# Fetching part of x through ScalarE's queue, and placing mask casts and the own tokens' rows later, in a hybrid attention layer

**Trace summary.** How to read it: one execution, slowest core, us unless ns; L and a number is a source line. 1 busy time by engine, 2 the same in 40 slices (tenths; PEclk the granted TensorE clock), 3 DMA queues, 4 the chain that set the end, 5 groups by cost and what they waited for, 6 DMA issues and landing times.

```text
span 172.3 us, 3192 instructions; the slowest of 8 cores (170.5 to 172.3 us)
## 1 busy us (share of the span) xinstructions
PE 161.8 (94%) x1239; PEld 117.5 (68%) x1239; DVE 87.4 (51%) x185; ACT 68.3 (40%) x138; POOL 49.0 (28%) x44
## 2 busy tenths in 40 slices
PE   6789899999999999969999999999999999999990
PEld 6665666666766886458899887777777765546650
DVE  0342854755446409999710035995783476015412
ACT  3140531443126458513431253469655332235020
POOL 5002444331524203779933060333232000000001
PEclk9999999999999999999999999999999999999998
DMA  4999999999999998899467295033752999993001
GB/s 70 246 321 318 340 312 349 290 301 309 327 332 335 322 318 270 246 302 283 159 165 251 25 306 169 0 124 126 297 167 92 326 282 286 332 353 127 4 0 61
DMA packets 15135, 39.83 MB, mean 231 GB/s; under 512 B 3088, under 2 KB 3600, under 8 KB 15120
## 3 DMA queue, kind: packets, MB, share of 16 engines
q1 hardware_dynamic: 14832, 39.51, 72.5%
q10 hardware_dynamic: 288, 0.11, 0.4%
HBM read 39.35 MB, written 0.26 MB: 230 GB/s over the span
## 4 chain that ended last, share of the span: by engine, by line
PE 45%; issue 25%; DMA 15%; DVE 6%; SPq 5%; POOL 1%; ACT 1%; POOLq 0%; ACTq 0%
DMA selm_raw<-in_selm 9%; PE bank L894 9%; PE bank L896 8%; PE bank L895 8%; DMA xT<-in_xT 5%; SPq L299 3%; PE bank L918 3%; PE bank L1086 2%; PE bank L1004 2%; PE bank L1000 2%; PE bank L1221 2%; PE bank L1009 2%; PE bank L1195 2%; DVE B L283 2%; PE bank L1240 1%
## 5 line engine op out<-in xcount | busy, mean ns | idle before, releaser
L351 POOL TENSOR_TENSOR w_lo<-raw,w_hi 128x768 fp32r<-128x768 f32 (+2 forms) x24 | 36.1, 1511 | 54.8 <-ACT w_hi L396 54.7
L894 PE MATMUL bank<-w_hi,h_hi 128*128 128x264 f32 (+1 forms) x64 | 23.1, 360 | 1.6 <-DVE B L283 1.6
L894 PE MATMUL bank<-h_hi,w_hi 128*128 128x512 f32 x52 | 21.7, 417 | 0.0
L895 PE MATMUL bank<-w_lo,h_hi 128*128 128x264 f32 (+1 forms) x64 | 21.6, 337 | 0.0
L896 PE MATMUL bank<-w_hi,h_lo 128*128 128x264 f32 (+1 forms) x64 | 21.5, 336 | 0.0
L396 ACT ACTIVATE w_hi<-raw 128x768 fp32r<-128x768 f32 (+2 forms) x24 | 16.8, 699 | 11.0 <-DMA raw<-in_w 5.5
L896 PE MATMUL bank<-h_hi,w_lo 128*128 128x512 f32 x52 | 20.4, 393 | 0.0
L895 PE MATMUL bank<-h_lo,w_hi 128*128 128x512 f32 x52 | 20.4, 392 | 0.0
L1043 PE MATMUL bank<-raw,h_own 128*64 128x512 f32 x64 | 15.3, 600 | 0.0
L894 PEld LDWEIGHTS bank<-w_hi,h_hi 128*128 128x128 f32 x64 | 12.0, 188 | 4.5 <-DVE B L283 1.8
L513 ACT ACTIVATE pT<-bank 128x512 f32<-128x512 f32 x12 | 7.2, 597 | 19.8 <-PE bank L1221 19.8
(11 more groups left out here) (204 smaller groups left out, 260.4 us busy)
## 6 DMA issues: line engine op xcount, KB each, us to landing
raw<-in_ada SPq DMA_DIRECT2D x16, 512.0 KB, 13.2
raw<-in_wq SPq DMA_DIRECT2D x8, 512.0 KB, 15.6
raw<-in_gate SPq DMA_DIRECT2D x8, 512.0 KB, 3.9
raw<-in_wz SPq DMA_DIRECT2D x8, 512.0 KB, 7.2
raw<-in_wo SPq DMA_DIRECT2D x8, 512.0 KB, 8.8
raw<-in_w SPq DMA_DIRECT2D x8, 384.0 KB, 13.3
raw<-in_w2nd SPq DMA_DIRECT2D x8, 260.0 KB, 6.9
raw<-in_fv SPq DMA_DIRECT2D x8, 256.0 KB, 4.8
```

The costliest lines, as they stand in the source:

```text
L351: pool.tensor_tensor(w_lo[:, s, 0:w], raw[:, UNIT[u] % NRAW, 0:w], w_hi[:, s, 0:w].bitcast(F32), ALU.subtract).then_inc(split_done, 1)
L894: pe.matmul(dst, l_hi, r_hi, start=start, stop=False)
L895: pe.matmul(dst, l_hi, r_lo, start=False, stop=False)
```

**Timings so far.**

| what | value |
|---|---|
| time, median of 3 runs | 176.07 us (174.99 to 176.54) |
| time of the profiled execution | 174.12 us |
| span of the profiled execution, slowest core | 172.3 us |
| spans of the 8 cores | 170.5 to 172.3 us |
| mean granted TensorE clock of the cores | 0.982 to 1.000 |
| TensorE matmul busy | 161.8 us (94%) |
| VectorE, ScalarE, GpSimd busy | 87.4, 68.3, 49.0 us |
| DMA | 39.83 MB, mean 231 GB/s |

**Reference program.**

```python
def rms_norm(x, g):
    xf = x.astype(jnp.float32)
    y = xf * lax.rsqrt(jnp.mean(xf * xf, axis=-1, keepdims=True) + RMS_EPS)
    return y.astype(x.dtype) * g
...
def fox_attention(q, k, v, log_f):
    b, h, s, d = q.shape
    scale = d ** -0.5
    cum = jnp.cumsum(log_f.astype(jnp.float32), axis=-1)
    kpos = jnp.arange(s)

    def block(i):
        q0 = i * Q_BLOCK
        qb = lax.dynamic_slice_in_dim(q, q0, Q_BLOCK, axis=2)
        cb = lax.dynamic_slice_in_dim(cum, q0, Q_BLOCK, axis=2)
        tq = q0 + jnp.arange(Q_BLOCK)
        logits = (jnp.einsum('bhqd,bhkd->bhqk', qb, k, preferred_element_type=jnp.float32) * scale
                  + cb[..., :, None] - cum[..., None, :])
        p = masked_softmax(logits, kpos[None, :] <= tq[:, None])
        return jnp.einsum('bhqk,bhkd->bhqd', p.astype(v.dtype), v)

    o = lax.map(block, jnp.arange(s // Q_BLOCK))
    return o.transpose(1, 2, 0, 3, 4).reshape(b, h, s, d)
...
def hybrid_layer(x, c, g_pre, g_post, w_ada, b_ada, w_in, b_forget, w_cmp_k1, w_cmp_k2,
                 w_cmp_v1, w_cmp_v2, pe_cmp_k, pe_cmp_v, w_out, cos, sin):
    b, s, _ = x.shape
    shift, scale, gate = jnp.split(jax.nn.silu(c) @ w_ada + b_ada, 3, axis=-1)
    h = rms_norm(x, g_pre) * (1.0 + scale[:, None, :]) + shift[:, None, :]
    proj = h @ w_in
    offsets = [int(o) for o in np.cumsum(IN_SPLITS)[:-1]]
    (fq, fk, fv, ff, fz, nq, kc, vc, ks, vs, kw, vw, ng, nz) = jnp.split(proj, offsets, axis=-1)

    def heads(t, n):
        return t.reshape(b, s, n, HEAD_DIM).transpose(0, 2, 1, 3)

    log_f = jax.nn.log_sigmoid((ff + b_forget).astype(jnp.float32)).transpose(0, 2, 1)
    o_fox = fox_attention(heads(fq, FOX_HEADS), heads(fk, FOX_HEADS), heads(fv, FOX_HEADS), log_f)
    y_fox = o_fox.transpose(0, 2, 1, 3).reshape(b, s, FOX_WIDTH) * jax.nn.silu(fz)

    q_n = apply_rope(heads(nq, NSA_HEADS), cos, sin).reshape(b, NSA_KV_HEADS, NSA_GROUP, s, HEAD_DIM)
    kc_c = nsa_compress(apply_rope(heads(kc, NSA_KV_HEADS), cos, sin), w_cmp_k1, w_cmp_k2, pe_cmp_k)
    vc_c = nsa_compress(heads(vc, NSA_KV_HEADS), w_cmp_v1, w_cmp_v2, pe_cmp_v)
    gates = jax.nn.sigmoid(ng).reshape(b, s, NSA_HEADS, 3).transpose(0, 2, 1, 3)
    gates = gates.reshape(b, NSA_KV_HEADS, NSA_GROUP, s, 3)
    o_nsa = nsa_attention(q_n, kc_c, vc_c,
                          apply_rope(heads(ks, NSA_KV_HEADS), cos, sin), heads(vs, NSA_KV_HEADS),
                          apply_rope(heads(kw, NSA_KV_HEADS), cos, sin), heads(vw, NSA_KV_HEADS),
                          gates)
    y_nsa = o_nsa.transpose(0, 2, 1, 3).reshape(b, s, NSA_WIDTH) * jax.nn.silu(nz)

    y = jnp.concatenate([y_fox, y_nsa], axis=-1) @ w_out
    return x + gate[:, None, :] * rms_norm(y, g_post)
```

**Modification.** Three edits. (1) Pieces 1 and 3 of x (chunks 2 and 3, and chunk 6; 768 KB) are issued by ScalarE, ahead of its fetch of vecT and the identity, instead of by SyncE. (2) The masks are fetched behind unit w2nd 3 instead of behind wq 4, and VectorE's four casts of them stand behind nk_low(1) instead of ahead of its first work on the banks. (3) The own tokens' chain moves two chunks later: x_own is fetched behind w6 4, its squares, sums, root and spread come two chunks later, and ScalarE's eight modulations of own tokens (0.36 us each) come together behind chunk 7.

```diff
--- before.py
+++ after.py
@@ -83,6 +83,7 @@
 
 XPARTS = ((0, 2), (2, 4), (4, 6), (6, 7), (7, 8))
 XPIECE = (0, 0, 1, 1, 2, 2, 3, 4)
+X_ACT = (1, 3)
 
 
 
@@ -290,6 +291,8 @@
         @block.sync
         def _(sp):
             for i, (k0, k1) in enumerate(XPARTS):
+                if i in X_ACT:
+                    continue
                 sp.dma_start(xT[:, k0:k1, :], d["xT"][:, k0:k1, 0:SEQ]).then_inc(x_in[i], 16)
             for n, u in enumerate(UNITS):
                 if n >= NRAW:
@@ -297,7 +300,7 @@
                 kind, i = u
                 w = WIDTH[kind]
                 sp.dma_start(raw[:, n % NRAW, 0:w], d[kind][i]).then_inc(raw_landed[n % NRAW], 16)
-                if u == ("w6", 2):
+                if u == ("w6", 4):
 
                     sp.wait_ge(var_done, NT)
                     sp.dma_start(x_own[:, :, :], d["xT"][:, :, SEQ:XW]).then_inc(xo_in, 16)
@@ -311,7 +314,7 @@
                     sp.dma_start(w2k[:, 1, :], d["w2k"]).then_inc(small_in, 16)
                     sp.dma_start(w2v[:, :], d["w2v"]).then_inc(small_in, 16)
                     sp.dma_start(bf[:, :], d["b_forget"]).then_inc(small_in, 16)
-                if u == ("wq", 4):
+                if u == ("w2nd", 3):
                     sp.dma_start(mask_raw[:, :], d["mask"]).then_inc(mask_in, 16)
                     sp.dma_start(selm_raw[:, :, :], d["selm"]).then_inc(mask_in, 16)
                 if u == ("gate", 7):
@@ -356,13 +359,12 @@
                 pool.wait_ge(swapped, 4 * i + 4)
                 pool.tensor_tensor(t_swap[:, i, :], t_swap[:, i, :], cs[:, 1, :], ALU.mult).then_inc(sin_done, 1)
 
-            for n in range(5):
+            for n in range(7):
                 low(n)
             pool.wait_ge(var_done, NT + 1)
             pool.tensor_tensor(rstd_col[0:OWN, NT:NT + 1], var[0:OWN, NT:NT + 1], mhalf[0:OWN, NT:NT + 1], ALU.pow)\
                 .then_inc(root_done, 1)
-            for n in range(5, KD):
-                low(n)
+            low(7)
             sine(T_KC)
             sine(T_KS)
             for n in range(KD, KD + 4):
@@ -378,6 +380,9 @@
 
         @block.scalar
         def _(act):
+            for i in X_ACT:
+                k0, k1 = XPARTS[i]
+                act.dma_start(xT[:, k0:k1, :], d["xT"][:, k0:k1, 0:SEQ]).then_inc(x_in[i], 16)
             act.dma_start(vecT[:, :], d["vec_cols"]).then_inc(cols_in, 16)
             act.dma_start(ident, d["consts"][:, 0:P]).then_inc(ident_in, 16)
             act.wait_ge(cols_in, 16)
@@ -408,16 +413,14 @@
                 act.wait_ge(mod_done, 2 * c + 2)
                 act.activation(h_hi[:, c, :], xT[:, c, :], ACT.Identity, bias=shift[:, c:c + 1], scale=amul[:, c:c + 1])\
                    .then_inc(h_hi_done, 1)
-                if c == 3:
+                if c == 5:
                     act.wait_ge(xo_in, 16)
                     act.activation(sq_odd[:, 0, :].rearrange("p (k t) -> p k t", k=KD), x_own[:, :, :], ACT.Square)\
                        .then_inc(osq_own, 1)
-                elif c == 5:
-                    act.wait_ge(rstd_ready, 2)
-                    act.activation(rstd_own[:, :], OWN_RSTD, ACT.Copy).then_inc(rstd_done, 1)
-                elif c >= 6:
-                    for k in range(4 * (c - 6), 4 * (c - 5)):
-                        own_high(k)
+            act.wait_ge(rstd_ready, 2)
+            act.activation(rstd_own[:, :], OWN_RSTD, ACT.Copy).then_inc(rstd_done, 1)
+            for c in range(KD):
+                own_high(c)
 
             def swap_quarters(i):
                 act.wait_ge(acc_ready, i + 1)
@@ -626,10 +629,10 @@
                 if c + 1 < KD:
                     normalise(c + 1)
                     ada_copy(c + 1)
-                if c == 4:
+                if c == 6:
                     dve.wait_ge(var_ready, 2)
                     dve.tensor_scalar(var[0:OWN, NT:NT + 1], OWN_SUM, 1.0 / DM, EPS, ALU.mult, ALU.add).then_inc(var_done, 1)
-                elif c == 5:
+                elif c == 7:
                     dve.wait_ge(xo_in, 16)
                     dve.wait_ge(osq_own, 1)
                     dve.wait_ge(rstd_done, 2)
@@ -645,13 +648,6 @@
                 dve.wait_ge(sin_done, i + 1)
                 dve.wait_ge(cos_done, i + 1)
                 dve.tensor_tensor(k32[:, i, :], k32[:, i, :], t_swap[:, i, :], ALU.add).then_inc(k32_done, 1)
-
-            dve.wait_ge(mask_in, 32)
-
-            for h in range(2):
-                dve.tensor_scalar(mask_n[HD * h:HD * h + HD, :], mask_raw[0:HD, :], -1.0, None, ALU.mult).then_inc(consts_done, 1)
-            dve.tensor_copy(mask_f[:, :], mask_raw[:, :]).then_inc(consts_done, 1)
-            dve.tensor_copy(selm_r[:, :, :], selm_raw[:, :, :]).then_inc(consts_done, 1)
 
 
             dve.wait_ge(own_done, KD)
@@ -710,6 +706,13 @@
             q_low(1)
             nk_low(0)
             nk_low(1)
+            dve.wait_ge(mask_in, 32)
+
+            for h in range(2):
+                dve.tensor_scalar(mask_n[HD * h:HD * h + HD, :], mask_raw[0:HD, :], -1.0, None, ALU.mult).then_inc(consts_done, 1)
+            dve.tensor_copy(mask_f[:, :], mask_raw[:, :]).then_inc(consts_done, 1)
+            dve.tensor_copy(selm_r[:, :, :], selm_raw[:, :, :]).then_inc(consts_done, 1)
+
             hid_dve(0)
             dve.wait_ge(kcb_hi_done, 2)
             for g in range(2):
@@ -931,10 +934,8 @@
                 if c:
                     pe.wait_ge(mod_done, 2 * c)
 
-                if c == 5:
+                if c == 7:
                     pe.wait_ge(var_done, NT + 1)
-                if c == 6:
-                    pe.wait_ge(rstd_done, 2)
                 for i in range(2):
                     last = pe.transpose(MISC_BANK[:, i * P:i * P + P], ada_sb[:, i * P:i * P + P], ident)
                 last.then_inc(col_ready, 1)
@@ -955,7 +956,7 @@
             def own_sums():
 
                 pe.wait_ge(osq_own, 1)
-                pe.wait_ge(mod_done, 10)
+                pe.wait_ge(mod_done, 14)
                 for k in range(KD):
                     last = pe.matmul(OWN_SUM, sq_odd[:, 0, k * OWN:k * OWN + OWN], ones[:, 0:1], start=(k == 0), stop=(k == KD - 1))
                 last.then_inc(var_ready, 1)
@@ -963,7 +964,7 @@
             def own_spread():
 
                 pe.wait_ge(root_done, 2)
-                pe.wait_ge(mod_done, 12)
+                pe.wait_ge(mod_done, 16)
                 pe.matmul(OWN_RSTD, rstd_col[0:OWN, NT:NT + 1].to_broadcast([OWN, P]), kon[0:OWN, K_ID:K_ID + OWN],
                           start=True, stop=True).then_inc(rstd_ready, 1)
 
@@ -1021,9 +1022,9 @@
                         columns(3)
                     if c + 2 < KD and i == 2:
                         ada(c + 2)
-                    if c == 3 and i == 3:
+                    if c == 5 and i == 3:
                         own_sums()
-                    if c == 4 and i == 3:
+                    if c == 6 and i == 3:
                         own_spread()
                     if c + 2 < KD and i == 5:
                         columns(c + 2)
```

**Effect.** The edit cost 3.8% of the run time.

The changed kernel took 181.39 us (median, 180.93 to 181.71) beside 175.89 us for the kernel before (174.99 to 176.54): a ratio of 1.0375, 95% interval 1.0336 to 1.0415. All ratios here are those on record, over the fast runs of both kernels (some executions fall into a slower state), and so differ a little from the quotient of the medians beside them, 1.031 here. The time lies above the range of the prediction. The profiled execution took 181.71 us.

What follows compares the result with a forecast made beforehand. The prediction took TensorE to bound the kernel, busy 161.8 of 172.3 us. Its terms, +1.6 us at the start and -1.6 us for B, summed to near nothing: 176.2 us, between 174.0 and 179.2.

Steps and rivals of the forecast that it cites:

- loss at the start: Start of the kernel, squares of x: the last square ends 0.3 to 2.8 us later, about 1.6 in the middle.
- what would be lost at the start: Start: VectorE's first square waits for the identity, now behind 768 KB of x on ScalarE's queue; about 1.6 us.
- when the identity would land: Start, ScalarE's queue: the identity lands about when all of x has, at 9.9 us, or 12.4 at the earlier pace.
- strongest way to a slower end: Start: identity shares the engines with SyncE's w_ada, lands near 14 us; start 4.4 us later, time about 179 us.
- what follows the identity: Start, after the identity lands: 0.8 us, then four squares of 0.69 us; the last ends between 13.5 and 16.0.
- the gain of 1.6 us behind the first stage: After the first stage: without mask casts VectorE begins about 3 us sooner, so TensorE's 1.59 us wait for B goes.

**Why the prediction was wrong.**

The kernel became 3.75% slower because of the split of x alone: with that edit by itself the ratio was 1.0389, and with the other two edits by themselves 0.9991. Behind 768 KB of x on ScalarE's queue, the identity that VectorE needs first was used at 13.9 us instead of 6.8, and the first main matmul began at 27.9 us instead of 19.9 (medians over the cores). The forecast was no change (176.2 us), as the sum of a loss at the start of 1.6 us and an equal gain between the first stage and the second pass.

- **Right: what would be lost at the start.** The forecast named the constants on ScalarE's queue, behind the pieces of x, as the danger. TensorE had no slack behind it, so nearly all of the 8.0 us reached the end: the spans' medians are 171.6 and 179.1 us.
- **Wrong: when the identity would land.** The prediction set 9.9 to 12.4 us, about 11.2 in the middle, on the argument that it lands about when all of x has. It was used at 12.4 to 14.3 us, 13.9 in the median: 2.8 us of the miss. SyncE, with only three pieces of x, passes on to the weights w_ada while ScalarE's queue is still under way, and the two share the bandwidth. With w_ada held back until the identity was there, it came at 11.6 us, inside the range. With the constants put ahead of x on ScalarE's queue, the identity came at 6.6 us, but x itself was late (one core's last pieces at 13.67 and 16.33 us), TensorE's clock was low while it waited, and the kernel still was 2.5% slower. So the cause is the lost order as a whole: before, on one queue, all of x came ahead of the first weights, and the constants had a queue to themselves. The prediction had this as its strongest way to a slower end (the identity near 14 us), and priced it at 4.4 us at the start where 8.0 us were lost.
- **Wrong, and the larger part: what follows the identity.** The prediction added 0.8 us and four squares of 0.69 us, 3.6 us in all, and took the sums behind the last square as unchanged, about half a microsecond: 4.1 us from the identity to the end of the sums. In the medians it was 7.7 us (13.9 to 21.6). On the slowest core the 0.8 us held (14.09 to 14.85). But the third and fourth odd square each wait for TensorE's sums of an earlier pair, since two buffers hold the squares; before, x came so slowly that this did not show. From the first odd square to the last one's end it was 4.4 us (14.85 to 19.24), and the last sums end 3 us later still (22.30). So of the 6.4 us by which the loss at the start was forecast too small (8.0 beside 1.6), 2.8 are the landing and 3.6 are this chain, and of these about 2.1 are the clock (next point) and 1.5 the squares and sums that wait for each other.
- **Missed: the clock.** TensorE had nothing to do from 5.9 to 13 us, and its granted clock fell to 0.50 for the sums that now were on the path. With idle matmuls sized to bridge that time, and nothing else changed, the clock stayed at 1.00, the way from the identity to the end of the sums took 5.6 us instead of 7.7, and the kernel was 2.49% slower than before instead of 3.75%: 2.2 of 175.2 us. The rest of the loss stays when the clock does, so lateness is the larger term.
- **Wrong: the gain of 1.6 us behind the first stage.** The forecast took off the wait of TensorE's second pass for the tile B, read on the slowest core, and put its end down to the mask casts that moved away. The wait did vanish on all cores, but with the split alone, the casts where they were, it vanished too. The cores of the kernel before waited 0 to 1.6 us there. Without the split the time did not move measurably (0.9991, interval 0.9949 to 1.0033), although in the traces the stretch behind the first main matmul became shorter, 150.6 instead of 151.7 us in the median. The slowest core decides the time, and without the split that was one which began its main matmuls 2 us later than the median core and waited for B nowhere. Why the median core gained nothing either, over all the runs compared (171.0 and 170.9 us), stays open.
- **Not foreseen: 0.7 us lost in the first stage.** The late start let the weights pile up, so that GpSimd's split of the second chunk's weights (w_lo) begins right behind the first's and meets h_lo, VectorE's subtraction for the low part of the chunk. One row from the kernel before, and two from the changed kernel's timeline:

```profile
20.98 0.69 DVE L617 TENSOR_TENSOR h_lo<-h,h_hi 128x512 fp32r<-128x512 f32 x1
```
```profile
27.51 3.79 POOL L354 TENSOR_TENSOR w_lo<-raw,w_hi 128x768 fp32r<-128x768 f32 x2 [3.45 <-ACT w_hi L401]
...
29.65 2.21 DVE L620 TENSOR_TENSOR h_lo<-h,h_hi 128x512 fp32r<-128x512 f32 x1
```

  The subtraction h_lo took 0.69 us in the kernel before and 2.21 us here, and the second chunk's matmuls follow the first's after 6.4 us instead of 5.7. No run was made for this term, but one core of the run with w_ada held back parts it from the rest. On its core 0 GpSimd was idle during h_lo:

```profile
24.95 1.82 POOL L355 TENSOR_TENSOR w_lo<-raw,w_hi 128x768 fp32r<-128x768 f32 x1 [3.44 <-ACT w_hi L402]
...
27.08 0.69 DVE L621 TENSOR_TENSOR h_lo<-h,h_hi 128x512 fp32r<-128x512 f32 x1
...
27.84 2.23 POOL L355 TENSOR_TENSOR w_lo<-raw,w_hi 128x768 fp32r<-128x768 f32 x1 [1.07 <-ACT w_hi L402]
```

  There h_lo took 0.69 us, the second chunk followed after 5.7 us, and from the first main matmul to the end it was 150.6 us, beside 151.2 to 151.4 us on the other seven cores, where h_lo took 2.2 us or more.

The parts add up: the main matmuls start 8.0 us later, the stretch behind that start is 0.5 us shorter (151.2 instead of 151.7 us in the median: the wait for B gone, the 0.7 us of h_lo lost), and the span of the median core is 7.5 us longer.

The Trainium skill, "DMA: Bandwidth & Descriptors", section "Issuing engines are not separate DMA queues", says that DMAs from different engines run on the same 16 DMA engines and interleave, and that issuing from more engines saves only the issuing time. The traces agree on the bytes: over the first 22 us the eight cores moved 261 to 278 GB/s before and 261 to 277 GB/s in the changed kernel. The Trainium skill, "SBUF — State Buffer", section "Who interferes with whom", says that a VectorE instruction with two SBUF inputs contends with a GpSimd instruction that reads SBUF. The rows fit that: h_lo took 2.21 us beside GpSimd's w_lo and 0.69 us with GpSimd idle, though no run here shows that the reads are the reason.

**To carry to other kernels.**

Where bandwidth is the limit at the start, as here, a second queue brought no bytes sooner; it only changed their order. So look what stands last on each queue and who waits for it first, above all small constants at the head of an engine's program, and what the relieved queue does next with its time. If a landing moves by several us, look also at what the waiting TensorE does meanwhile: idle time cost clock in the work right behind it here. And a wait read on the slowest core is a gain in the time only if no other core then becomes the slowest for another reason; look at when each core starts.

**What the runs showed of the hardware.**

- Two queues together were no faster than one: 263 and 265 GB/s over the first 22 us of the same core (core 3, before and changed), 5.79 and 5.82 MB.
- A 64 KB transfer issued at 2.26 us behind 816 KB on the same queue was used 11.8 us later, while the other queue was full of 384 and 512 KB transfers; with the other queue stopped behind its part of x, the identity came 2.3 us earlier in the median.
- After some 7 us without a matmul the sums of squares ran at a granted clock of 0.50, the lower of the two levels (0.66 us for the eight records of one square's sums, beside 0.43 us at 1.00), and it was 1.00 again by about 22 us.
- VectorE's subtraction of two 128x512 fp32 tiles took 0.69 us with GpSimd idle and 2.21 us beside two GpSimd subtractions of 128x768 that followed each other without a gap.
